# Eight adaLN weight units of layer 1 taken from the mixer's blocks T20 to OUT1 of layer 0 into its feed-forward part

## What was changed

The four units of layer 1's FFN shift (`SH_F`), which stood ahead of T20, PB0, PB1 and T21, now stand ahead of FG1, FU1, FG2 and FU2. The four of its FFN gate (`GT_F`), which stood ahead of PC0, PC1, OUT0 and OUT1, now stand ahead of FG3, FU3, FG4 and FU4. They come after the four units of layer 0's FFN gate, which stay ahead of FG0. The sum of `SH_F` moves from after PC0 to after FG3; that of `GT_F` stays in layer 1. Nothing else changes: the same 1 MB transfers, matmuls and sums are made.

```diff
@@ ADA_BEFORE
         (0, (1, SC_M), ("U1", "T00", "T01", "T10")), (0, (1, SC_F), ("PA0", "PA1", "POOL", "T11")),
-        (0, (1, SH_F), ("T20", "PB0", "PB1", "T21")), (0, (1, GT_F), ("PC0", "PC1", "OUT0", "OUT1")),
-        (0, (0, GT_F), ("FG0",) * 4), (1, (1, GT_M), ("G0",) * 4)):
+        (0, (0, GT_F), ("FG0",) * 4), (0, (1, SH_F), ("FG1", "FU1", "FG2", "FU2")),
+        (0, (1, GT_F), ("FG3", "FU3", "FG4", "FU4")), (1, (1, GT_M), ("G0",) * 4)):
     for _q, _b in enumerate(_blocks):
         ADA_BEFORE.setdefault((_l, _b), []).append((*_vector, _q))
@@ ADA_AFTER
-        (0, (1, SC_M), ("PA0",)), (0, (1, SC_F), ("T20",)), (0, (1, SH_F), ("PC0",)), (0, (0, GT_F), ("FU0", "FG1")),
+        (0, (1, SC_M), ("PA0",)), (0, (1, SC_F), ("T20",)), (0, (0, GT_F), ("FU0", "FG1")), (0, (1, SH_F), ("FG3",)),
         (1, (1, GT_M), ("A0", "G1")), (1, (1, GT_F), ("V0", "V1"))):
```

## What the kernel has to compute

```python
c_act = jax.nn.silu(c)
for l in range(DEPTH):                                   # 2 layers, D = 1024, S = 512
    ada = (c_act @ w_ada[l] + b_ada[l])[:, None, :]      # w_ada[l]: 1024 x 6144
    sh_m, sc_m, gt_m, sh_f, sc_f, gt_f = jnp.split(ada, 6, axis=-1)
    h = rmsnorm(x, g_mix[l]) * (1.0 + sc_m) + sh_m
    z = h @ w_in[l] + b_in[l]
    ...                                                  # u, v, p, a, a_gate, gates from z
    y_a = spatial_gating(u, v, ...) @ w_pa[l]
    y_b = multiscale_pool(p, ...) @ w_pb[l]
    y_c = conformer_conv(a, a_gate, ...) @ w_pc[l]
    merged = gates[:, :, 0] * y_a + gates[:, :, 1] * y_b + gates[:, :, 2] * y_c
    x = x + gt_m * (merged @ w_out[l])
    h = rmsnorm(x, g_ffn[l]) * (1.0 + sc_f) + sh_f
    g_part, u_part = jnp.split(h @ w_ffn_in[l], 2, axis=-1)
    x = x + gt_f * ((jax.nn.silu(g_part) * u_part) @ w_ffn_out[l])
return rmsnorm(x, g_final)
```

## Baseline

| | before |
|---|---|
| time, median of 3 runs | 701.59 us (700.34 to 704.17) |
| span of the profiled execution, slowest core (core 1) | 694.4 us |
| span of core 7; of core 3, the shortest | 688.5 us; 681.0 us |
| mean granted clock of core 1; of core 7 | 0.869; 0.935 |
| TensorE (PE) busy, core 1 | 609.1 us, 88% |
| VectorE (DVE), ScalarE (ACT) busy | 473.2 us, 311.2 us |
| weight queue, share of 16 engines | 96.0%, 226.10 MB |
| adaLN matmuls, line 1339 (48 units) | 55.9 us busy |

### One profiled run, no edit

The page is one execution under the profiler, slowest core; times in us unless marked ns, Lnnn a source line. Parts: engine busy times, 40 slices in busy tenths (PEclk is TensorE's granted clock), DMA queues, the critical chain, the costliest instruction groups (busy, mean ns, idle before and its releaser), DMA issues.

```text
span 694.4 us, 8246 instructions; the slowest of 8 cores (681.0 to 694.4 us)
## 1 busy us (share of the span) xinstructions
PE 609.1 (88%) x3050; PEld 391.3 (56%) x3050; DVE 473.2 (68%) x960; ACT 311.2 (45%) x415; POOL 0.2 (0%) x4
## 2 busy tenths in 40 slices
PE   2559999999999888886999999699996999699973
PEld 0237778766576665664888878488633342233310
DVE  5255699999898948748678858799999733522103
ACT  1125544643352659434777765488332243122300
POOL 0000000000000000000000000000000000000000
PEclk9858999999999989776888888999997888688887
DMA  8999999999999999999999988899999999999992
GB/s 240 337 324 337 340 345 343 342 324 340 343 349 337 332 339 344 346 342 327 341 348 322 315 297 304 290 332 341 346 343 335 336 338 348 346 347 324 344 346 82
DMA packets 31851, 226.61 MB, mean 326 GB/s; under 512 B 3592, under 2 KB 3720, under 8 KB 4676
## 3 DMA queue, kind: packets, MB, share of 16 engines
q1 hardware_dynamic: 31812, 226.10, 96.0%
HBM read 225.82 MB, written 0.26 MB: 326 GB/s over the span
## 4 chain that ended last, share of the span: by engine, by line
PE 56%; DVE 20%; DMA 16%; ACT 3%; issue 2%; SPq 1%; DVEq 0%; ACTq 0%
DMA raw<-weights_in 16%; PE psum L1266 15%; PE psum L1276 9%; PE psum L1277 9%; PE psum L1278 9%; DVE conv L954 7%; DVE wlo L826 6%; PE psum L1339 3%; PE psum L1256 2%; PE psum L1268 2%; PE psum L1393 1%; ACT whi L560 1%; PE psum L1272 1%; PE psum L1273 1%; PE psum L1462 1%
## 5 line engine op out<-in xcount | busy, mean ns | idle before, releaser
L826 DVE TENSOR_TENSOR wlo<-raw,whi 128x1024 fp32r<-128x1024 f32 x184 | 218.2, 1221 | 41.6 <-ACT whi L560 40.9
L560 ACT CAST whi<-raw 128x1024 fp32r<-128x1024 f32 x184 | 187.0, 1050 | 132.3 <-DMA raw<-weights_in 108.2
L1276 PE MATMUL psum<-whi,h 128*128 128x512 f32 x256 | 112.1, 438 | 14.9 <-DVE wlo L826 12.8
L954 DVE SCALAR_TENSOR_TENSOR conv<-zc,col,conv 128x128 f32<-128x128 f32 (+1 forms) x480 | 115.9, 315 | 0.3
L1277 PE MATMUL psum<-whi,h 128*128 128x512 f32 x256 | 106.1, 414 | 0.0
L1278 PE MATMUL psum<-wlo,h 128*128 128x512 f32 x256 | 106.0, 414 | 0.0
L1339 PE MATMUL psum<-raw,cact 128*32 128x256 f32 x768 | 55.9, 428 | 23.6 <-DMA raw<-weights_in 22.4
L1276 PEld LDWEIGHTS psum<-whi,h 128*128 128x128 f32 x256 | 52.4, 205 | 31.9 <-issue 18.3
L570 ACT COPY half<-psum 64x512 f32<-64x512 f32 x38 | 21.9, 576 | 90.3 <-PE psum L1266 87.8
L1277 PEld LDWEIGHTS psum<-whi,h 128*128 128x128 f32 x256 | 52.4, 205 | 12.3 <-issue 2.2
L1278 PEld LDWEIGHTS psum<-wlo,h 128*128 128x128 f32 x256 | 52.2, 204 | 11.5
(11 more groups left out here) (213 smaller groups left out, 731.1 us busy)
## 6 DMA issues: line engine op xcount, KB each, us to landing
raw<-weights_in SPq DMA_DIRECT2D x212, 1024.0 KB, 15.7
ws_t<-ws_in SPq DMA_DIRECT2D x2, 512.0 KB, 21.1
fix<-fixed_in SPq DMA_DIRECT2D x1, 704.0 KB, 30.7
x_w<-x_in SPq DMA_DIRECT2D x1, 512.0 KB, 12.4
col<-cols_in SPq DMA_DIRECT2D x1, 336.0 KB, 12.5
x_e<-x_in SPq DMA_DIRECT2D x1, 256.0 KB, 13.5
ws_t<-ws_in SPq DMA_DIRECT2D x1, 256.0 KB, 31.8
y_out<-tmp_a SPq DMA_DIRECT2D x2, 128.0 KB, 2.3
```

The costliest lines, as they stand in the source:

```text
L560: nc.scalar.copy(hi_slot(s), raw_slot(s)).then_inc(*hi_done.up(s))
L826: V.tensor_tensor(lo_slot(s), raw_slot(s), hi_slot(s).bitcast(f32), ALU.subtract).then_inc(*lo_done.up(s))
L954: i = V.scalar_tensor_tensor(out=a, in0=zs, scalar=w, in1=a, op0=ALU.mult, op1=ALU.add)
L1276: pe.matmul(to, hi, w_hi, start=start, stop=False)
```

## Expected

The prediction took the weight stream as tighter from T20 to OUT1 and TensorE in core 1's FFN. With core 7 slowest at about 688.5 us, 6 us came off: 701.6 - 6 = 695.6, predicted as 695.5 us, range 691.5 to 700.

## Timing with the edit

Faster: a run takes 0.61% less time than it did.

| | before | changed |
|---|---|---|
| time, median, first chip | 704.38 us (20 runs) | 699.25 us (20 runs) |
| ratio to the kernel before, first chip | | 0.9939 (95% interval 0.9921 to 0.9957) |
| ratio, second chip | | 1.0007 (0.9971 to 1.0042) |
| ratio, third chip | | 0.9983 (0.9952 to 1.0015) |
| spans of the profiled execution, shortest to slowest core | 681.0 to 694.4 us | 689.5 to 696.5 us |

The change made the kernel 0.6% faster on the chip on which it was first timed, and made no difference that can be measured on the two other chips on which it ran. (The ratios leave out executions in which the cores of one die ran more than 1% longer at a lower clock, or which took over 1.5% longer than the fastest.) The second and third value are those of the first run of experiments and of the last.

A forecast was written before the change was run, and what follows sets the result against it.

The forecast's parts named there:

- From T20 to OUT1 the stream is the tighter limit: Layer 0, T20 to OUT1: weights limit more tightly than TensorE; core 1's 6.8 us of waits should go.
- the two waits counted as gone: Core 1, T20 to OUT1: TensorE's 4.0 us for a result behind late weights, 2.8 us for the split of weights.
- The wait for the merged half: Core 1, before the FFN: about 1.2 us deducted from the gain for a unit that fills a wait there.
- The units' matmuls, 8 x 1.16 = 9.3 us, only move: TensorE's adaLN work for the eight units, 9.3 us, moves from T20 to OUT1 into layer 0's FFN.
- The queue's idle time allows only about 9 us: Core 1: 10.6 us of gain, limited by the FFN's idle queue to about 9; end near 685, not 694.4 us.
- Core 7 has no idle queue to fill: Core 7, FFN: queue share 1.00, so it stays at about 688.5 us and becomes slowest, 6 us off the span.
- The base: Whole kernel: the 701.6 us from which the forecast took 6 us of span to get 695.6 us.
- The rival: T20 to OUT1: waits come from convolution and merge and reappear; FFN pays most of 9.3 us; 706 us; slower 0.11.

## Review

### Why the prediction was wrong: the freed stretch left the queue idle

On the first chip the prediction had the direction, and its range (691.5 to 700 us) held the time of 699.25 us; on the two others no change could be measured. The size was wrong, and so was the step that gave it. It forecast 701.6 - 6 = 695.6 us, 0.9% faster; measured were 0.6% (ratio 0.9939, 0.9921 to 0.9957) on the first chip, and 1.0007 and 0.9983 on two others, where the intervals include no change.

**The main cause.** The weights come as one stream of 1 MB transfers, in program order, through a ring of ten buffers. Taking eight transfers (24 us) out of T20 to OUT1 leaves a gap, as this count shows for core 1. From the convolution's mean (in block PB0) to TensorE's transposes of h2, the normalised input of the FFN, it used 23 units before, 13 of weights and 10 of adaLN, and uses 17 now. At 1 MB per 3.07 us (342 GB/s) that was 71 us of stream for a stretch of 73.0 us (246.4 to 319.4 us), and is 52 us for one of 59.9 us (241.5 to 301.4 us). The ring fills, and the queue stands idle between 240 and 320 us: 4 to 7.2 us on every core of the first trace after, 4.8 to 10.4 us on the other two chips, where in the trace before it was under 1 us. The change thus traded idle time in the FFN, which only cores with a low clock had (4.8 and 8.4 us on cores 0 and 1), for idle time before the FFN, which all cores have.

Core 1, at a low clock, broke even: its stream fell from 342 to 311 GB/s between 236 and 311 us, 2.3 MB or 7 us, and rose from 315 to 339 GB/s between 340 and 440 us, 2.4 MB. Core 7, at a high clock before, fell from 343 to 315 GB/s in the first stretch, 2.1 MB or 6 us, and got nothing back. On the second chip cores at a clock of 0.92 and more went from 697.2 to 702.9 us and on the third from 696.4 to 702.2 us, while cores under 0.91 went from 704.8 to 704.9 and from 705.3 to 704.3 us. The time is that of the slowest core, and in the kernel before that was mostly one with a low clock; so a loss of almost 6 us on the others hardly shows in it. An eleventh buffer in the changed kernel took 3.1 us off the high-clock cores, and nothing off those of the kernel before (697.4 after 696.4 us): the idle time before the FFN costs time at the end.

Point by point:

- *From T20 to OUT1 the stream is the tighter limit, so 6.8 us of TensorE's waits there go.* Only half right. The transfers left the chain of waits, and h2's transposes start 18.0 us earlier. But the two waits counted as gone were 8.2 us on core 1 afterwards: the one behind late weights fell from 4.0 to 1.9 us, those for VectorE's remainders rose from 2.8 to 6.3 us. From the convolution's mean to the transposes TensorE did nothing for 11.4 us before and for 11.4 us after. The stretch got 13.1 us shorter because TensorE was busy for less: six adaLN units fewer (7.0 us), and the other matmuls took 6.1 us less, at a granted clock of 0.95 in place of 0.83. The wait for the merged half grew from 2.2 to 3.3 us, 1.1 us, where 1.2 us was forecast.
- *The units' matmuls, 8 x 1.16 = 9.3 us, only move.* Mis-sized: between the dense matmuls of the FFN one unit costs 1.46 us (a pair of blocks went from 13.5 to 16.4 us), 11.7 us for eight. It didn't matter. With these matmuls cut to an eighth the changed kernel took 709.27 us beside 708.55 us uncut. The trace shows such a unit as 1.26 us, and its starts give the 1.46 us. The Trainium skill, in "Perfetto Trace Analysis", Tensor Engine Instruction, says that TensorE's ends are computed by the profiler and not observed; by that rule starts are the safer measure.
- *The queue's idle time allows only about 9 us, so core 1 ends near 685 us.* This is the step that failed. The bound was taken from the idle time in one stretch, as if none could arise in another. Core 1 lost its 9 us in the FFN and got 4.5 us of idle queue, in bytes 7 us of stream, between 236 and 311 us; its span was 695.1 us.
- *Core 7 has no idle queue to fill and stays at about 688.5 us.* Failed for the same reason: no idle time to fill is also no protection against getting some. It had 6 us of it before the FFN, and a span of 695.0 us.
- *The base.* The prediction took 6 us off a median of 701.6 us, using a trace whose slowest core stood at 694.4 us. In the later executions with all matmuls the time stood 1.7 to 1.9 us above the slowest core's span (698.28 beside 696.5 us), so that trace was of a faster execution than the three timed ones, most of its cores at 0.93; it would fit the fastest of the kernel's twenty, 696.14 us. From trace to trace the slowest core's span grew, from 694.4 to 696.5 us, where 688.5 us was forecast. That the time still came into the range, on the right side, was luck: the sum had been taken off a slower execution than the one it was read from. The trace before showed the cores' division into two kinds, but not that their shares differ from execution to execution; the gain to be had hangs on that.
- *The rival, the waits are not the weights' and the FFN pays for the matmuls, 706 us.* Its price didn't come, as the chain lost its transfers and the FFN's matmuls cost nothing where the stream sets the pace; but waits did reappear in the first stretch, for VectorE's remainders (2.8 to 6.3 us). The loss that did come, a full ring and an idle queue, wasn't among the ways considered.

What stays open: why the first chip gave 0.9939 and the others none. On it nearly all cores of the changed kernel ran at clocks of 0.85 to 0.91 and ended at 694.6 us; its runs of the kernel before have only one trace, so whether more of their cores had a low clock, where the change loses nothing, wasn't seen. Another possible part, not tested: between 60 and 120 us the queue moved 339 to 342 GB/s on the first chip and 331 to 338 on the second, some 12 us over 226.1 MB by estimate. The changed kernel, whose stream sets the pace, was 9.3 us slower on the second chip (708.55 after 699.25 us), the kernel before only 4.1 us (708.43 after 704.38 us). The full ring explains the direction by cores, not each size: with only four of the eight units moved a ratio of 0.986 to 0.990 was expected, and 0.9977 (0.9944 to 1.0011) came out; its queue was idle for 1.6 to 7.2 us before the FFN, and its high-clock cores lost only 1.0 us by it.

### What to carry to other kernels

Filler transfers in an in-order stream are to be balanced, not cleared out: for each stretch compare the time of its transfers with the time that the compute needs once it no longer waits, and move only the surplus that the ring can hold. An idle queue in one stretch bounds a gain only if the stretch that gives transfers away stays busy; here half of the move (four units) left the slowest core 3.2 us shorter than the whole. And for a kernel on several cores, price the change on each kind of core: a change that evens them out can lengthen the mean span (699.4 to 703.4 us on the second chip) and move the slowest core much less (704.6 to 706.3 us).

### What the runs showed of the hardware

- The granted clock differs by pairs of cores in one program. Cores 0 to 7 of one execution had 0.938, 0.926, 0.869, 0.870, 0.939, 0.937, 0.937, 0.936, and which pair had the low value changed. In the kernel before, cores under 0.91 ended 7.6 us (second chip) and 8.9 us (third) after those at 0.92 and more; in the changed kernel, whose queue had a share of 0.99 or 1.00 in the FFN at either clock, 2.0 and 2.1 us.
- Between 60 and 120 us, with a share of 0.99 or 1.00, the queue moved 339 to 342 GB/s on the first chip, 331 to 338 on the second and 327 to 337 on the third, all eight cores streaming. The Trainium skill ("DMA: Bandwidth & Descriptors", Specifications) gives a limit of about 358 GB/s from HBM for one core; these stretches stay 4 to 9% under it.
- The same program got another clock in the same stretch of another execution: core 7 of the changed kernel, 340 to 440 us, had 0.79 in the trace of the first chip, 0.95 on the second and 0.81 on the third. It was 93.4%, 87.8% and 99.3% busy there, with a queue share of 1.00, 0.99 and 1.00. A high busy share goes with a low clock in these rows; which of the two brings the other they don't tell.
